# Three-branch attention: four score banks from the first step, later queries and compressed scores through one accumulator bank

**Profiler page.** How to read it: one execution, slowest core, us unless ns; L and a number is a source line. 1 busy time by engine, 2 the same in 40 slices (tenths; PEclk the granted TensorE clock), 3 DMA queues, 4 the chain that set the end, 5 groups by cost and what they waited for, 6 DMA issues and landing times.

```text
span 1914.3 us, 27397 instructions
## 1 busy us (share of the span) xinstructions
PE 1838.7 (96%) x10554; PEld 1447.5 (76%) x10554; DVE 1023.0 (53%) x2006; ACT 828.5 (43%) x1569; POOL 592.7 (31%) x421
## 2 busy tenths in 40 slices
PE   8999999998888999999999999999999999999998
PEld 6878889843223778767888888889878888888886
DVE  3270442521111859663467676842577625767677
ACT  4223651311111543375554544353377655444543
POOL 4344431011110233356322223233055643232221
PEclk9999999999999999999999999999999999999999
DMA  7223403699998512121132223222203012233321
GB/s 239 96 97 117 139 1 154 248 395 419 420 419 357 183 45 89 55 79 41 49 132 88 88 89 123 97 93 67 45 2 89 2 45 89 88 132 109 112 88 45
DMA packets 86867, 252.06 MB, mean 132 GB/s; under 512 B 12212, under 2 KB 19700, under 8 KB 74448
## 3 DMA queue, kind: packets, MB, share of 16 engines
q1 hardware_dynamic: 81344, 238.79, 33.8%
q0 software_dynamic: 4592, 9.30, 1.3%
q10 hardware_dynamic: 800, 2.20, 0.3%
HBM read 241.89 MB, written 15.73 MB: 135 GB/s over the span
## 4 chain that ended last, share of the span: by engine, by line
PE 86%; DVE 5%; DMA 4%; ACT 3%; issue 2%; POOL 0%; SPq 0%; DVEq 0%; ACTq 0%; POOLq 0%
PE psA L1606 42%; PE psS L2054 5%; PE psA L1649 3%; PE psA L2018 3%; PE psO L2352 2%; PE psO L1836 2%; PE psT L1836 2%; PE psS L1836 2%; PE psT L2402 2%; DMA big<-in_w_down_e 2%; DVE x L3087 2%; DMA scr<-in_w_down_e 1%; PE psA L1471 1%; PE psA L1785 1%; PE psS L2389 1%
## 5 line engine op out<-in xcount | busy, mean ns | idle before, releaser
L1290 POOL TENSOR_TENSOR w_slot<-ring,w_slot 128x1024 fp32r<-128x1024 f32 (+1 forms) x81 | 214.1, 2658 | 523.2 <-ACT w_slot L2431 523.0
L1606 PE MATMUL psA<-hT_hi,w_slot 128*128 128x512 f32 x960 | 297.9, 389 | 0.0
L2431 ACT ACTIVATE w_slot<-ring 128x1024 fp32r<-128x1024 f32 (+2 forms) x183 | 196.8, 1086 | 162.9 <-DVE ring L3087 75.0
L1606 PEld LDWEIGHTS psA<-hT_hi,w_slot 128*128 128x128 f32 x960 | 180.2, 188 | 37.3
L1606 PE MATMUL psA<-hT_lo,w_slot 128*128 128x512 f32 x480 | 186.7, 389 | 0.0
L3087 DVE TENSOR_TENSOR w_slot<-ring,w_slot 128x1024 fp32r<-128x1024 f32 x98 | 119.9, 1224 | 115.7 <-ACT w_slot L2431 115.7
L3087 DVE TENSOR_TENSOR x<-psA,x 128x512 f32<-128x512 f32 (+1 forms) x186 | 117.2, 662 | 104.1 <-PE psA L1606 68.8
L1606 PE MATMUL psA<-w_slot,hid_part 128*128 128x512 f32 x672 | 161.4, 389 | 0.0
L2431 ACT ACTIVATE big<-psA 128x512 f32<-128x512 f32 (+6 forms) x134 | 61.7, 482 | 207.4 <-PE psA L1606 126.3
L1606 PEld LDWEIGHTS psA<-w_slot,hid_part 128*128 128x128 f32 x672 | 126.2, 188 | 26.1
L2431 ACT ACTIVATE scr<-scr,stat 128x384 f32<-128x384 f32 (+3 forms) x224 | 123.7, 554 | 19.1 <-DVE stat L4077 9.8
(11 more groups left out here) (557 smaller groups left out, 4447.3 us busy)
## 6 DMA issues: line engine op xcount, KB each, us to landing
ring<-in_mlp_w SPq DMA_DIRECT2D x32, 2048.0 KB, 8.0
ring<-in_w_in SPq DMA_DIRECT2D x8, 2048.0 KB, 8.0
ring<-in_w_gate_e SPq DMA_DIRECT2D x14, 1024.0 KB, 15.8
ring<-in_w_up_e SPq DMA_DIRECT2D x14, 1024.0 KB, 21.6
ring<-in_w_down_e SPq DMA_DIRECT2D x13, 1024.0 KB, 28.0
big<-in_w_down_e SPq DMA_DIRECT2D x12, 1024.0 KB, 27.6
ring<-in_ab_w_in SPq DMA_DIRECT2D x5, 2048.0 KB, 8.1
scr<-in_w_down_e SPq DMA_DIRECT2D x7, 1024.0 KB
```

Source lines behind the costliest of these rows:

```text
L1290: nc.gpsimd.tensor_tensor(part(w_lo, c), raw_piece(c), part(w_hi, c).bitcast(F32), ALU.subtract)\
L1606: ins = pe.matmul(o, a, b, start=(at == 1), stop=(at == 3 * len(terms)))
L2431: return nc.scalar.activation(o, i, f, **kw)
```

**Timings so far.**

| what | before |
|---|---|
| median of 3 runs | 1921.88 us (1916.72 to 1922.1) |
| profiled execution, its own time | 1916.08 us |
| profiled execution, span | 1914.3 us |
| busy share of the span: TensorE (PE) | 96% |
| VectorE (DVE), ScalarE (ACT), GpSimd (POOL) | 53%, 43%, 31% |
| mean granted TensorE clock | 0.989 |

**Reference program.**

```python
kc = compress(k_cmp, pe_k, wk1, wk2)          # 31 compressed keys and values
vc = compress(v_cmp, pe_v, wv1, wv2)
...
    s_c = jnp.einsum('bqghd,bngd->bghqn', qb, kc) * scale
    p_c = masked_softmax(s_c, cmp_end[None, :] <= t[:, None])
    o_c = jnp.einsum('bghqn,bngd->bqghd', p_c.astype(vc.dtype), vc)
...
    s_s = jnp.einsum('bqghd,bgqkd->bghqk', qb, k_g) * scale
    p_s = masked_softmax(s_s, valid_s[:, :, None]).astype(v_g.dtype)
    o_s = jnp.einsum('bghqk,bgqkd->bqghd', p_s, v_g)
...
    s_w = jnp.einsum('bqghd,bkgd->bghqk', qb, kw) * scale
    p_w = masked_softmax(s_w, valid_w).astype(vw.dtype)
    o_w = jnp.einsum('bghqk,bkgd->bqghd', p_w, vw)
    out = gb[..., 0:1] * o_c + gb[..., 1:2] * o_s + gb[..., 2:3] * o_w
```

**Change tried.** All scores take the four banks psS and psA in turn from step 0. The eight jobs all go through psO[1], the second output accumulator, idle until the second tile's values; each waits until the job before it has been copied out. They stand in steps 3, 5, 7, 10, 13, 16, 19 and 22 in place of 3, 4, 5, 6, 7, 9, 12 and 13. The first value product into psO[1] waits for the last of them. The unread products move to psO[0], one each in steps 4 to 12 in place of two each in steps 4 to 15. The wait for the compressed keys and values (cmpc) moves to step 2.

```diff
-AHEAD, MORE_BANKS, PRESPLIT = 2, 16, (82, 86, 90, 94, 138, 140, 142, 144)
+AHEAD, DENSE, PRESPLIT = 2, 13, (82, 86, 90, 94, 138, 140, 142, 144)
...
-NSA_STEPS = (3, 4, 5, 6, 7, 9, 12, 13)
+NSA_STEPS = (3, 5, 7, 10, 13, 16, 19, 22)
...
         def score_bank(i):
 
-            return psS[i % 2] if i < MORE_BANKS else (psS + psA)[i % 4]
+            return (psS + psA)[i % 4]
...
+        def in_attention(n):
+
+            return 0 <= n - JOBS["nsa"] < WIDTH["nsa"]
+
         def bank(n):
...
+            if in_attention(n):
+                return psO[1]
             return psA[n % 2]
...
                 if n in APART or n in ASIDE:
                     return bank(n)
+                if in_attention(n):
+                    if in_attention(n - 1):
+                        copied(pe, n - 1)
+                    return bank(n)
                 before = before_in_bank(n)
...
                 if n == 0:
-                    copied_all(pe, "cmpc", 2)
-                    pe.wait_ge(query_lo, 10)
+                    pe.wait_ge(query_lo, 12)
...
                     if it["first"] and bank_of >= 2:
                         pe.wait_ge(n_out_lo, bank_of - 1)
+                    if it["first"] and bank_of == 1:
+                        copied(pe, nsa_job("cmp", 3))
...
-                    pe.matmul(psO[1][:, 0:160], ident, upto[:, 0:160], start=True, stop=True)
+                    pe.matmul(psO[0][:, 0:160], ident, upto[:, 0:160], start=True, stop=True)
...
-                    if 4 <= i < MORE_BANKS:
-                        beside_first_scores(2)
+                    if 4 <= i < DENSE:
+                        beside_first_scores(1)
...
-                        if i == MORE_BANKS:
-                            copied(pe, nsa_job("cmp", 2))
-                            copied(pe, nsa_job("cmp", 3))
+                        if i == 2:
+                            copied_all(pe, "cmpc", 2)
                         o = score_bank(i)
                         if it["kind"] == "cmp":
+                            for b in range(2):
+                                copied(pe, nsa_job("cmp", 2 * it["c"] + b))
```

**Predicted.** TensorE, gapless from 1405 us, was to carry any change in the first 25 us to the end. The 5.5 us of removed products were counted as spent on the one-bank chain, so no change: 1922.5 us, range 1914 to 1929.

**After the run.** Change in run time: +0.35%.

The changed kernel took 1926.1 us (median of 8 runs, 1923.21 to 1927.58) beside 1920.0 us for the kernel before (8 runs): ratio 1.0035, 95% interval 1.0027 to 1.0044. It is slower by a third of a per cent, and the forecast of no change was wrong by that little; 1926.1 us lies inside the stated range, and the ratio just beyond the 0.3% for which the prediction gave a chance of 0.23.

The account below looks back on a forecast made before the run.

Parts of the forecast that it names:

- forecast of no change: Whole kernel: 1922.5 us, the saved products spent on waits at the attention's start; within 0.3% had chance 0.5.
- The chain: Attention's start: one bank for eight jobs makes each wait for the copies before it; TensorE waits over 1 us per link.
- The link: From query 4's start to the next transposes into its bank: 4.2 us, with under 3 us of TensorE work between.
- the sum: Attention's start: query 4 at 1378.7, four links of 4.2 us, then 1 and 4 us; step 22's scores near 1400.5.
- the rival: Attention's start: fewer unread products leave TensorE busy perhaps 60%, clock falls, about 1928 us; slower by over 0.3%: 0.23.
- The saved 5.5 us: Attention's start: 15 of 24 unread products, 0.37 us each, fall away, freeing 5.5 us of TensorE's time.
- The four score banks: Attention's start: scores taking four banks should give back one of the 2 us by which step 22's scores come later.
- What is lost at the start reaches the end: From 1405 us on TensorE is busy without a gap, so each microsecond won or lost earlier should reach the end.

**Why the forecast of no change was a little too low.**

The main cause of the measured loss is that the eight jobs of the attention's start share one accumulator bank, so each waits until the one before it has been copied out by ScalarE and then VectorE. TensorE waits 1.5 to 2.5 us at each of the four links from query 4 to the third compressed job, and in or just behind these waits its clock falls to half, which lengthens the links again. With the banks of before put back, and the changed kernel's steps and unread products kept, the ratio to the kernel before fell from 1.0035 to 1.0000. With only the score banks put back, and the one job bank kept, it stayed at 1.0034. With VectorE's copy alone taken out of the cycle of the one bank it fell to 1.0005.

Point by point:

- **The chain was forecast, and is what limits the start.** The prediction had TensorE waiting over 1 us at each link. The trace shows 2.20, 2.46, 1.52 and 2.12 us at the four links behind queries 4 to 7.
- **The link was mis-sized.** It was taken as 4.2 us, from query 4's bank cycle before. That query stood in step 5, ahead of any transposed probabilities. From step 7 on ScalarE copies these too, and a query's copy waits behind them for TensorE's next transpose. The trace of the kernel before already held such a cycle, which the prediction left out: query 5's, one step later, took 7.2 us (1377.69 to 1384.91), and its copy stood behind a copy of transposed probabilities (psT) for which ScalarE had waited 2.48 us. With the clock held at full by added unread products the links took 4.6, 4.8, 4.6 and 5.7 us, 19.7 in place of 16.8; in the changed kernel as it is, 22.3 us. Scores of step 22 came 37.8 us after the first ones, where the sum gave 29.8 and the kernel before needed 27.9. Of the 8.0 us between sum and trace the four links hold 5.5; query 4 stood 1.0 us later than in the sum, and from the third compressed job to the scores of step 22 passed 6.4 us in place of 5.
- **The clock was the rival and became the fact.** The prediction gave about 1928 us if the clock fell for want of unread products; it fell, to half for 23.9 us, and the time was 1926.1. (3.4 of these us stand ahead of query 4, behind a wait for the compressed keys that the change moved to step 2; with the score banks of before put back they were gone, and the ratio was the same.) That step failed: the sum was made at full clock, though its own estimate had TensorE idle for some 40% of the stretch. Holding the clock at full, with the chain left in place, brought the ratio from 1.0035 to 1.0016, so about half of the loss is the clock's and half the chain's; the intervals, 1.0027 to 1.0044 and 1.0006 to 1.0025, leave that split rough.
- **The saved 5.5 us were not 5.5 us.** With the smaller number of unread products put alone into the kernel before, it took 1917.64 us against 1919.72: about 2 us of gain by the medians and none in the traced attention (153.0 us against 152.1), with 10.2 us at half clock. The other products had filled waits, or held the clock; no run separates the two.
- **The four score banks gave nothing back that shows**, where the prediction had 1 us: with two score banks and the one job bank the ratio was 1.0034, with four 1.0035. The interval of the former, 1.0020 to 1.0048, would hide 1 us; in the traces the attention took 160.8 us with two and 161.5 with four.
- **What is lost at the start reaches the end.** The stretch to step 22 grew by 9.9 us between the two traces, that to the attention's last scores by 9.4. The medians differ by 6.1 us; each trace is one execution.
- **Part of the nearness is luck.** The forecast of 1922.5 us started from a median of three, 1921.88; eight executions gave 1920.0. So the time was missed by 3.6 us, but the step from before to after, forecast at 0.6 us, by 5.5.

Query 5's bank cycle in the timeline of the kernel before, TensorE's and ScalarE's rows, up to the next transposes into its bank:

```profile
1377.69 0.60 PE L1471 MATMUL psA<-const,tok 128*128 128x128 f32 x4
...
1381.69 0.28 ACT L2431 ACTIVATE big<-psT 128x128 f32<-128x128 f32 x1 [2.48 <-PE psT L2402]
...
1382.25 1.18 ACT L2431 ACTIVATE nsa_q<-psA 64x512 fp32r<-64x512 f32 x2
...
1384.91 0.66 PE L1471 MATMUL psA<-const,tok 128*128 128x128 f32 x4 [1.86 <-DVE nsa_q L3087]
```

The Trainium skill, TensorE: Matmul & The Clock Gate, section "A second HAM failure mode: psum-queue depth-cycling", describes a kernel whose TensorE idles briefly and often between groups as it cycles through PSUM banks, so that the clock swings between its two levels and throughput falls. This case's trace agrees as to the swings: the granted clock went down and up three times between 1375 and 1410 us, and no wait of TensorE there was longer than 2.46 us.

What a microsecond at half clock costs isn't settled in general: the runs with the old banks, with fewer unread products alone and with the short cycle spent 6.8, 10.2 and 10.2 us at half clock and yet lay within 0.12% of the kernel before. Each of them changed something else too, and of the kernel before only one execution was traced, with 0 us; its mean granted clock lay between 0.987 and 0.991 from execution to execution.

**What to carry to other kernels.**

Before giving several evacuated results one bank to free others, work out the cycle of that bank in the order of the engines that copy it out, with all that stands ahead of the copy in their queues, and compare it with the work that TensorE has between two uses; here links of 4.6 to 5.7 us at full clock stood against 2.4 us of TensorE's work behind query 4. Where the sum says that TensorE will wait, its clock belongs in the sum and not in the margin, because TensorE's own steps may be part of the link it waits for. In this kernel the scarce bank was the one with the long cycle (jobs with two copies in series), more than the ones with the many users (scores): with two banks for the jobs and two for the scores TensorE's waits of 1.1 to 1.7 us moved to the scores, and the time was that of the kernel before.

**What the runs showed of the hardware.**

In the changed kernel the granted clock fell to half three times: at about 1375.9 us, 1.1 us behind a wait of TensorE of 1.38 us; at about 1386.0 us, within a wait of 2.20 us; and at about 1392.8 us, 0.5 us behind one of 2.46 us. A wait of such a length isn't always followed by a fall. The kernel before, with 24 unread products at its start, waited 1.63 and 1.86 us for its last two queries at a granted clock of 1.00; with 9 of them it waited 1.81 and 1.64 us at the same two places and spent 10.2 us at half clock.

TensorE's busy share of 10 us doesn't tell either. With the jobs further apart it was busy for 6.20 of 10 us, with waits of 1.82 and 1.98 us, and was granted 1.00; in the kernel before with fewer unread products it counted as busy for 7.54 us and was granted 0.56. The prediction had gone by that share. An instruction also counts for longer at half clock: the records of the unread products averaged 306 ns in the kernel before and 408 ns in that run.

Time at half clock needn't show as a loss: the kernel before with fewer unread products spent 10.2 us at half clock and took 0.9988 of the time. But 15 products were taken out there as well, so what the half clock cost in it stays open.

Products whose results nobody reads, placed in waits alone, held the clock at 1.00 from 1370 to 1420 us in the run that added them, and brought the changed kernel from 1.0035 to 1.0016.
